# Expert rows are accumulated onto h by DMA and tiles are normalised inside the experts' loop, six blocks a turn

### What is the reference?

```python
    h = h + mix @ w_out[l]
    u2 = rms_norm(h, norm2_g[l])
    y = hierarchical_moe(u2.reshape(B * S, D), ...)      # top-1 group, then top-2 experts in it
    h = h + y.reshape(B, S, D)
return rms_norm(h, final_g)

# hierarchical_moe: rows of a token are computed in blocks of 128 of one expert
hid = jax.nn.silu(xblk @ w_gate[e]) * (xblk @ w_up[e])
yb = hid @ w_down[e]
y = yb.reshape(P, D) * row_w[:, None]
return jnp.zeros_like(xt).at[row_tok].add(y)
```

### What does the change do?

Each token now has three keys: its two experts and a bin. Seven bins are sets of tokens whose experts are all done after expert 7, 15, 23, 28, 29, 30 or 31; a third indirect DMA per tile of tokens scatters the token's number into its bin's list, and the two entries of the experts' lists carry the routing weight beside the number. `slots` and `dest` are gone. The plan computes, for each block of the loop, which tile of finished tokens (or none) it treats, and how many turns of four tiles remain for a tail. In the loop, with six blocks a turn in place of four, a block's rows are scaled by their weights as they leave PSUM, and an indirect DMA with an add accumulates them onto the rows of h in DRAM; each add waits until the one before has landed. Beside it a tile of finished tokens goes through a pipeline over three blocks: gather of h, square (ScalarE) and root (GpSimd), normalisation (VectorE) and indirect store of the output. Rows with a number of 4096 or more are skipped. Buffers for gathered rows of u are three in place of four, and the index of a block is loaded six blocks ahead. Weights of the expert after the next are loaded at the start of a run, where before it was the third next. `combine` is gone; what is unfinished after the loop goes through the tail.

```diff
+BINS_END = (7, 15, 23, 28, 29, 30, 31)
+BINS = len(BINS_END)
+NS = E + BINS + 1
+KEYS = TOP + 1
 NB = T * TOP // P + E - 1
-U_SHIFT = 2
-U_BLK = 1 << U_SHIFT
+U_BLK = 6
+U_MULT, U_SHIFT = 43, 8
...
+                if not isinstance(g, int):
+                    scatter(g, b - 2)
                     scatter_done(g, b - 2)
-                if t == 1:
-                    pool.wait_ge(lists_zero.sem, 16)
-                if t >= 1:
-                    scatter(g, b - 1)
             for b in range(2):
                 tile(0, b)
             with pool.Fori(1, NT // 2) as g:
                 for b in range(2):
                     tile(g, b)
+            scatter(NT // 2 - 1, 0)
             scatter_done(NT // 2 - 1, 0)
...
+                chained(v.tensor_tensor(slot[:, 2:3], slot[:, 0:1], slot[:, 1:2], ALU.max))
+                chained(v.tensor_scalar(slot[:, 2:3], slot[:, 2:3], -float(BINS_END[GROUPS - 1]), 0.0, ALU.add, ALU.max))
+                chained(v.tensor_scalar(slot[:, 2:3], slot[:, 2:3], gif[:, 0:1], float(E), ALU.add, ALU.add))
+                chained(v.tensor_tensor(hot[:], iota_e[:].unsqueeze(1).to_broadcast([P, KEYS, NS]),
+                                        slot[:, 0:KEYS].unsqueeze(2).to_broadcast([P, KEYS, NS]), ALU.is_equal))
+                chained(v.tensor_tensor(sel[:, 0], hot[:, 0], hot[:, 1], ALU.add))
+                chosen_done.by(v.tensor_tensor(chosen[:], sel[:, 0], hot[:, 2], ALU.add))
...
             chained(v.tensor_copy(col[:, ITERS:ITERS + 1], iters[:]))
             planned.by(v.tensor_copy(tab[:], col[:]))
-            sl = slots[:].rearrange("p t (s k) -> p t s k", k=TOP)
-            chained(v.tensor_copy(row[:].rearrange("p (t k) -> p t k", k=TOP), sl[:, :, 0]))
-            chained(v.tensor_tensor(big[:], row[:].unsqueeze(2).to_broadcast([P, NT * TOP, E]),
-                                    io[:].unsqueeze(1).to_broadcast([P, NT * TOP, E]), ALU.is_equal))
-            chained(v.tensor_tensor(big[:], big[:], start[:].unsqueeze(1).to_broadcast([P, NT * TOP, E]), ALU.mult))
-            chained(v.tensor_reduce(row[:], big[:], AX.X, ALU.add))
-            chained(v.scalar_tensor_tensor(out=dest[:], in0=row[:].rearrange("p (t k) -> p t k", k=TOP),
-                                           scalar=float(P), in1=sl[:, :, 1], op0=ALU.mult, op1=ALU.add))
...
+            for n, e in enumerate(BINS_END):
+                step.step(v.tensor_scalar(ready_at[:, n:n + 1], end[:, e:e + 1], float(ADDS_OPEN), None, ALU.add))
+            BT = slice(E, E + BINS)
+            chained(v.tensor_tensor_scan(tile_end[:], nb[:, BT], zero[:, 0:BINS], 0.0, ALU.add, ALU.add))
...
+            chained(v.tensor_scalar(shift[:], nb[:, BT], -float(P), float(LIST), ALU.mult, ALU.add))
+            chained(v.tensor_scalar(due[:], step_no[:, 0:NBLK], ready_at[:, 0:1], nb[:, E:E + 1], ALU.is_ge, ALU.mult))
+            for n in range(1, BINS):
+                chained(v.tensor_scalar(part[:, 0:NBLK], step_no[:, 0:NBLK], ready_at[:, n:n + 1],
+                                        nb[:, E + n:E + n + 1], ALU.is_ge, ALU.mult))
...
+            chained(v.tensor_tensor_scan(got[:, 1:], one[:], due[:], 0.0, ALU.add, ALU.min))
...
+            chained(v.tensor_scalar(t4[:, 0:1], col[:, ITERS:ITERS + 1], float(U_BLK), -float(UNFINISHED), ALU.mult, ALU.add))
...
         gu_hi, gu_lo = (sb(n, [P, 2, KD, 2 * F], F32R) for n in ("gu_hi", "gu_lo"))
         dn_hi, dn_lo = (sb(n, [P, 2, FC, D], F32R) for n in ("dn_hi", "dn_lo"))
         idx = [sb(f"idx{b}", [P, 1], I32) for b in range(U)]
-        xg = [sb(f"xg{b}", [P, D]) for b in range(U)]
...
+        xg = [sb(f"xg{b}", [P, D]) for b in range(RING)]
         x_hi, x_lo = (sb(n, [P, 2, KD, P], F32R) for n in ("x_hi", "x_lo"))
...
+        fg = sb("fg", [P, D])
+        cidx = [sb(f"cidx{b}", [P, 1], I32) for b in range(U)]
+        hb = [sb(f"hb{b}", [P, D]) for b in range(RING)]
...
             n_iter = iterations(sp)
             with sp.Fori(0, NI) as g:
                 with sp.If(g < n_iter):
                     for b in range(U):
-                        gathered[b].wait(sp, g, 0)
...
-                        sp.sem_inc(begun.sem, 1)
-                        y_stored[b].by(sp.dma_start(y_blocks[g * U + b], ys[:, b]))
                         load = planned(sp, g * U + b, LOAD, 1)
...
-                            sp.wait_ge(gu_lo_done.sem, run * GU_PARTS + 2 * GU_PARTS)
-                            sp.wait_ge(dn_lo_done.sem, run * DN_PARTS + 2 * DN_PARTS)
-                            sp.sem_inc(begun.sem, 1)
-                            expert = planned(sp, run + 3, NTH, E - 1)
+                            run = planned(sp, g * U + b, RUN, E - 3)
+                            sp.wait_ge(gu_lo_done.sem, run * GU_PARTS + GU_PARTS)
+                            sp.wait_ge(dn_lo_done.sem, run * DN_PARTS + DN_PARTS)
+                            sp.sem_inc(begun, 1)
+                            expert = planned(sp, run + 2, NTH, E - 1)
                             with sp.If(sp.snap(run % 2) == 0):
+                                load_weights(expert, 0)
+                            with sp.Else():
                                 load_weights(expert, 1)
-                            with sp.Else():
-                                load_weights(expert, 0)
-                        with sp.If(g * U + (n_iter * U + b) < NBLK):
-                            sp.dma_start(y_blocks[sp.snap((g * U + (n_iter * U + b)) % NBLK)], no_rows[:]
-                                         ).then_inc(filled.sem, 16)
-                        with sp.Else():
-                            sp.sem_inc(filled.sem, 16)
-            sp.wait_ge(raw_in[0].sem, 96)
-            sp.wait_ge(filled.sem, n_iter * (16 * U))
+                        y_added.wait(sp, g, b - 1)
+                        sp.sem_inc(begun, 1)
+                        load_slot(g * U + (b + RING), nxt)
...
+            zeroed = [*xg, *hb, ys, hss]
+            for t in zeroed:
+                pool.memset(t[:], 0.0).then_inc(const_ready.sem, 1)
...
+            def gather(b, q):
+                pool.sem_inc(begun, 1)
+                gathered[q].by(pool.indirect_dma_start(xg[q][:], None, u_rows, rows_of(idx[b]),
+                                                       bounds_check=T - 1, oob_is_err=False))
+            def gather_h(b, q):
+                pool.sem_inc(begun, 1)
+                h_in[q].by(pool.indirect_dma_start(hb[q][:], None, h_rows, rows_of(cidx[b]),
+                                                   bounds_check=T - 1, oob_is_err=False))
+            def store_out(b, q):
+                pool.sem_inc(begun, 1)
+                out_stored[q].by(pool.indirect_dma_start(out, rows_of(cidx[b]), hb[q][:], None,
+                                                         bounds_check=T - 1, oob_is_err=False))
+            def add_y(b):
+                pool.sem_inc(begun, 1)
+                y_added.by(pool.indirect_dma_start(h_rows, rows_of(slot[b]), ys[:, b % 2], None,
+                                                   compute_op=ALU.add))
+            def root(total, width, squared, n, added, done, g, b):
...
                     for b in range(U):
-                        idx_in[b].wait(pool, g, 1)
+                        idx_in[(b + RING) % U].wait(pool, g, (b + RING) // U)
                         turned.wait(pool, g, b - 1)
-                        gather(b)
+                        gather((b + RING) % U, b % RING)
+                        last = (b - 2) % RING
+                        root(hss[:, last:last + 1], 1, h_squared, b, eps_added, rooted, g, b)
+                        for n in range(2):
+                            y_taken[n].wait(pool, g, b)
+                        y_added.wait(pool, g, b)
+                        add_y((b - 1) % U)
+                        rows_in[b].wait(pool, g, 1)
+                        out_stored[b % RING].wait(pool, g, b // RING)
+                        gather_h(b, b % RING)
                         split = planned(pool, g * U + b, SPLIT, 1)
                         with pool.If(split):
                             run = planned(pool, g * U + b, RUN, E - 1)
                             split_dn_lo(run + 1, pool.snap((run + 1) % 2, min_val=0, max_val=1))
-            for b in range(U):
-                pool.wait_ge(gathered[b].sem, n_iter * 16 + 16)
-                pool.sem_inc(begun.sem, 1)
+                        h_scaled.wait(pool, g, b + 1)
+                        store_out((b - 2) % U, last)
...
+            with pool.Fori(0, NTI) as t:
+                with pool.If(t < n_tail):
+                    tidx_in.wait(pool, t, TAIL_U)
+                    t_stored.wait(pool, t, 0)
+                    pool.sem_inc(begun, 1)
+                    for b in range(TAIL_U):
+                        t_in.by(pool.indirect_dma_start(tail[b][:], None, h_rows, rows_of(tidx[b]),
+                                                           bounds_check=T - 1, oob_is_err=False))
```

(110 more changed lines are left out.)

369 lines of the change are left out of this document (165 added, 204 removed).

### Where does the old version spend its time?

The page is one execution under the profiler, slowest core; times in us unless marked ns, Lnnn a source line. Parts: engine busy times, 40 slices in busy tenths (PEclk is TensorE's granted clock), DMA queues, the critical chain, the costliest instruction groups (busy, mean ns, idle before and its releaser), DMA issues. The chain is left out here.

```text
span 2596.4 us, 47219 instructions
## 1 busy us (share of the span) xinstructions
PE 2165.6 (83%) x13933; PEld 1871.7 (72%) x13934; DVE 1481.4 (57%) x2589; ACT 1256.6 (48%) x2380; POOL 483.7 (19%) x428
## 2 busy tenths in 40 slices
PE   3999999999999948999999659899999999998000
PEld 3998899898899836788888547778777777876000
DVE  5675667776667755666666543434444344443667
ACT  5555555555555534455455334444544454453333
POOL 2000000000000011322222222222223223231553
PEclk9999999999999978999999869999999999999555
DMA  4100110100010125334334267766767566662998
GB/s 150 34 33 32 36 53 32 40 32 32 32 57 32 40 71 165 139 137 144 139 145 145 81 210 247 263 208 205 244 233 242 188 228 232 225 218 104 346 357 333
DMA packets 214814, 382.08 MB, mean 147 GB/s; under 512 B 29505, under 2 KB 146241, under 8 KB 214786
## 3 DMA queue, kind: packets, MB, share of 16 engines
q1 hardware_dynamic: 185826, 284.95, 31.3%
q0 software_dynamic: 24352, 80.02, 9.6%
q10 hardware_dynamic: 4608, 16.78, 1.6%
HBM read 263.68 MB, written 118.02 MB: 147 GB/s over the span
## 5 line engine op out<-in xcount | busy, mean ns | idle before, releaser
L106 PE MATMUL proj<-u_hi,w_lo 128*128 128x256 f32 x1792 | 524.2, 293 | 57.4 <-ACTq L422 28.4
L107 PE MATMUL proj<-u_lo,w_hi 128*128 128x256 f32 x1792 | 507.1, 283 | 0.0
L108 PE MATMUL proj<-u_hi,w_hi 128*128 128x256 f32 x1792 | 506.9, 283 | 0.0
L106 PEld LDWEIGHTS proj<-u_hi,w_lo 128*128 128x128 f32 x1792 | 343.4, 192 | 77.9 <-issue 53.4
L107 PEld LDWEIGHTS proj<-u_lo,w_hi 128*128 128x128 f32 x1792 | 343.7, 192 | 1.2
L108 PEld LDWEIGHTS proj<-u_hi,w_hi 128*128 128x128 f32 x1792 | 343.6, 192 | 0.0
L106 PE MATMUL gu<-gu_hi,x_lo 128*128 (+1 forms) x680 | 280.6, 413 | 10.0 <-DVE gu_lo L1536 6.9
L108 PE MATMUL gu<-gu_hi,x_hi 128*128 (+1 forms) x680 | 272.0, 400 | 0.0
L107 PE MATMUL gu<-gu_lo,x_hi 128*128 (+1 forms) x680 | 272.0, 400 | 0.0
L1384 POOL DMA_INDIRECT xg<-u_rows,idx x88 | 86.0, 978 | 622.6 <-DMA idx<-lists 604.7
L817 POOL MEMSET zeros<- 128x1056 int32 x1 | 1.0, 978 | 947.0 <-POOLq L114 947.0
(11 more groups left out here) (287 smaller groups left out, 4762.6 us busy)
## 6 DMA issues: line engine op xcount, KB each, us to landing
y_rows<-ys SPq DMA_DIRECT2D x84, 512.0 KB
gu_raw<-in_w_gate SPq DMA_DIRECT2D x32, 1024.0 KB, 5.6
gu_raw<-in_w_up SPq DMA_DIRECT2D x32, 1024.0 KB, 8.1
dn_raw<-in_w_down SPq DMA_DIRECT2D x32, 1024.0 KB, 10.1
xt<-in_x SPq DMA_DIRECT2D x34, 512.0 KB, 4.6
mt<-mixT SPq DMA_DIRECT2D x34, 512.0 KB, 4.5
x_tile<-in_x SPq DMA_DIRECT2D x34, 512.0 KB, 5.1
h_rows<-h_tile SPq DMA_DIRECT2D x32, 512.0 KB, 2.6
```

What stands on the lines that cost most here:

```text
L106: pe.matmul(out, w_lo, x_hi, start=first, stop=False)
L107: pe.matmul(out, w_hi, x_lo, start=False, stop=False)
L108: return pe.matmul(out, w_hi, x_hi, start=False, stop=last)
```

### What were the times without the change?

| what | value |
|---|---|
| median of three runs | 2601.48 us (2597.71 to 2604.17) |
| the profiled execution: span | 2596.4 us |
| busy over the span: TensorE, VectorE, ScalarE, GpSimd | 2165.6, 1481.4, 1256.6, 483.7 us |
| moved by DMA over the span | 382.08 MB, 147 GB/s |
| blocks of experts' rows stored | 84 |
| span after the last of the experts' loop | about 203 us |

### Faster or slower?

The kernel now needs 3.5% less time.

The changed kernel takes 2507.62 us (2506.05 to 2510.95, four runs), the one before 2599.6 us (2596.88 to 2604.17, four runs): a ratio of 0.9646, 95% interval 0.9633 to 0.966. The profiled execution has a span of 2504.6 us, 91.8 us under the 2596.4 us of before.

A forecast was written before the change was run, and what follows sets the result against it. TensorE was taken to bind the experts' loop; in the 203 us combine after it TensorE idles and DMA engines are 88% busy. Sum: 2601 - 129 + 8 + 3 + 5 + 35 = 2523 us, range 2465 to 2615.

The forecast's parts named there:

- The tail, two turns of four tiles, 74 us with the last accumulate in place of 203: After the loop: some 10 us of last accumulate plus 64 us for two turns replace the 203 us combine, saving 129 us.
- Thirty-five us for the loop: In the experts' loop: a charge of 35 us for later gathers and weights.
- Later gathers and weights: In the experts' loop: the reason given for the 35 us charged.
- Neither VectorE nor ScalarE binds: In the loop: 1.3 us more a block on VectorE, 1.2 on ScalarE, engines 44% and 47% busy, so neither binds.
- The traffic: In the loop: DMA engines also carry accumulates, reads of h and the output, guessed at about 85% busy.
- The way to the other side: chained accumulates set the pace at 12.5 us: In the loop: accumulates at 12.5 us each cost 200 us more in place of 35, about 2690 us; slower given 0.17.
- The output projection, 5 us more: In the output projection: the longer choice of experts adds perhaps 5 us.
- Ahead of the loop, 11 us: Ahead of the first gather: about 8 us of zeroed tiles, and 3 us of small VectorE steps in the plan.

### Why was the prediction right, and where its steps missed?

The main cause of the result is the end of the kernel: the combine, 205.5 us in which TensorE had nothing to do, gave way to a tail of two turns with 70.9 us. These 134.6 us exceed what the rest of the change costs, 35.4 us in the loop and 21.7 us ahead of it, while the output projection gave 14.3 us back. The forecast was 2523 us, the time 2507.6 us. That the two lie so close is in part luck: the forecast charged 5 us to the output projection, which gave back 14.3 us, and 11 us to the stretch ahead of the loop, which took 21.7 us, and these misses offset each other in part.

**The tail, two turns of four tiles, 74 us with the last accumulate in place of 203.** Right: two turns and 70.9 us, of which 12.0 us pass before the tail's first gather, 33.3 us in the first turn and 25.6 us in the second. One term was too large: the gathers landed in 4.2 us at the median, with the DMA engines 25% busy, and not in the 8.4 us of the combine, where they were 88% busy. The root and the issues of the stores on GpSimd, 1.05 us and 6 us a turn, had no term of their own. With no tile normalised in the loop the tail needed nine turns and 314.0 us, and the kernel took 2724.0 us, so the gain hangs on the normalising in the loop: with this tail, the adds alone would have lost.

**Thirty-five us for the loop.** The sum came out right (35.4 us), but it was a lump with no parts behind it, and its closeness is luck: it is a difference of two larger terms. With the pipeline of finished tiles left out, the loop took 816.9 us, 46 less than before: TensorE's waits for gathered rows, 30.7 us in the kernel before, were gone, and its matmuls took 19 us less (792.25 us of busy time before, 773.05 there). Which part of the change brought these 46 us, the adds in place of stores, six blocks a turn, indices loaded further ahead or the order of the weights, was not separated. The pipeline then costs 81 us.

**"Later gathers and weights".** The forecast gave these as the reason for the 35 us; half right. TensorE's waits for gathered rows fell, from 30.7 to 22.5 us. Weights did come late (25.7 us of waits on ScalarE). What grew were TensorE's waits ahead of the down product, from 2.9 to 26.7 us, and for VectorE's product `hid`, from none that the profile shows to 14.6 us.

**"Neither VectorE nor ScalarE binds".** Right by busy share (56% and 54%), wrong as an argument. Each works in order, and TensorE waits for single results. Without the normalisation in the loop, 1.28 us of work a block at the median, the loop was 22 us shorter. VectorE stood 85.8 us ahead of it for GpSimd's root, and the normalisation took 1612 ns on average there against the 1285 ns of the combine. Seven of the 82 make up that difference: two took 2.5 us and five 6.2 us, and all seven overlap GpSimd's subtraction for the weights' low parts, `dn_lo`; the other 75 took 1.27 to 1.29 us. GpSimd's accumulates suffered in turn: their issue took 2.32 us at the median, and 1.63 us with the normalisation left out. The Trainium skill, SBUF — State Buffer, "Who interferes with whom", says that a VectorE instruction with two SBUF inputs contends with a GpSimd instruction that reads SBUF; this trace agrees, with 6.2 us in place of 1.28 beside two such subtractions.

**The traffic.** The share of 85% was 84%. With all rows of h and of the output skipped in the loop and all instructions kept, the loop was 26 us shorter. Of the pipeline's 81 us this run and the one without the normalisation (22 us) explain at most 48, and not as a clean sum; how the remaining 33 divide among the square, GpSimd's issues and the late weights was not settled.

**The way to the other side: chained accumulates set the pace at 12.5 us.** It did not happen, but it was near. In the changed kernel a block takes 10.7 us, and GpSimd waited only 2.6 us in the whole loop for an accumulate before the next. With the pipeline left out a block takes 9.7 us, and there GpSimd waited 268.8 us for them, 42 times; from one to the next that waited for it passed 7.0 to 12.1 us. With the expert weights loaded at their old moment it waited 71.3 us, and those intervals were 10.6 to 12.4 us, close to the 12.5 us that the forecast feared. The Trainium skill, DMA: Bandwidth & Descriptors, "Rules for kernel authors", asks that an accumulating DMA wait for the semaphore of an earlier one on the same bytes, and the kernel does; the traces show the price of that wait and not what happens without it. With the pipeline left out the adds stay, and TensorE's waits were under 9 us in all.

**The output projection, 5 us more.** This step missed, in its sign: the stage took 14.3 us less. GpSimd's scatters moved one turn later, and its folded squares no longer came late to TensorE. With three scatters in their old place the stage took 69.6 us more than in the changed kernel, 55.3 us more than in the kernel before, and the kernel 2570.2 us. The prediction had no term for that move; what the longer choice of experts costs by itself was not measured.

**Ahead of the loop, 11 us.** The forecast had 8 us of zeroed tiles and 3 us of small steps in the plan. Undersized: it was 21.7 us. The timeline of GpSimd shows all three terms, first one line of the kernel before and then the changed kernel.

```profile
1486.26 0.20 POOL L1151 MEMSET ones_p<- 128x128 bf16 x1 [6.79 <-POOLq L676]
```

```profile
1465.57 0.97 POOL L856 DMA_INDIRECT lists<-entry,at  x1 [0.30 <-issue]
1477.56 0.20 POOL L1180 MEMSET ones_p<- 128x128 bf16 x1 [11.02 <-POOLq L679]
...
1501.49 0.20 POOL L1472 MEMSET idn_m<- 128x128 f32 x1 [22.16 <-POOLq L1148]
...
1502.20 2.73 POOL L1479 MEMSET xg<- 128x1024 f32 x3
1504.88 2.74 POOL L1479 MEMSET hb<- 128x1024 f32 x3
1507.56 1.80 POOL L1479 MEMSET ys<- 128x2048 f32 x1
...
1510.71 1.07 POOL L1492 DMA_INDIRECT xg<-u_rows,idx  x1 [1.00 <-POOL slot L1484]
```

From VectorE's last copy of the output projection to the plan's matmul it took 6.4 us more, a term that the prediction did not have: behind the copy stand three scatters and not two, and GpSimd's idle time behind the last of them, where the code waits for their landing, was 11.02 us against 6.79. The plan took 6.6 us more from its matmul on and not 3, and the zeroed tiles with what follows them to the first gate matmul 8.7 us, where 8 were forecast.

**What the weights' order does.** The prediction named late weights, and had no term for where the load stands in SyncE's order of waits. Loading the third next expert again, behind a wait for the split, cost 60 us of loop (kernel 2571.5 us), with TensorE's waits for gathered rows at 67.5 us in place of 22.5; the new rule in the kernel before cost 78 us (2676.5 us), since SyncE reaches the load there only behind the wait for the block's rows; and loading one block earlier in the new kernel cost 34 us (2546.7 us), with those waits at 47.0 us. What decides is where the load stands in SyncE's order of waits, and what its 3 MB run into.

### What carries over to other kernels?

A stage in which the bounding engine is idle is worth its whole length when its work moves under a stage that this engine bounds, less what the moved work delays there; price that by the results that the bounding engine waits for, in the order in which the helpers produce them, and not by their busy shares. Where one in-order queue issues bulk loads and small index loads, every wait in its sequence is a wait of all that follows, and gathers issued beside a bulk load land late: 8.5 us after the issue in one case, where the median in the changed kernel was 5.2 us. A good place for a load in one kernel can be a bad one in the next: here the same rule gained 60 us in one and lost 78 in the other. Where GpSimd both feeds TensorE and issues indirect transfers that wait for another engine, a turn later can be the better place for them: here that place was worth 69.6 us.

### What did the runs show of the hardware?

An indirect accumulate of 128 rows of 4 KB onto DRAM kept GpSimd for 2.32 us at the median in the changed kernel (1.59 to 2.54), against 1.04 us for a gather of u; with VectorE's normalisation left out of the loop the median was 1.63 us. With the whole pipeline left out, 7.0 to 12.1 us passed from the start of one to the start of the next that waited for it.

In the loop of six blocks a turn the instruction queue moved 71 packets (0.58 MB), in the loop of four a turn 2 packets. The run without the pipeline had 71 as well, and with 816.9 us the shortest loop of all; what these packets cost, if anything, was not measured.

After a wait of 4.4 us TensorE ran for 2.7 us at a granted clock of 0.50 (1.2 GHz), the lower of its two levels, so a wait costs more than its length. Across the loop its busy time was 773.05 us at a granted clock of 1.00 with the pipeline left out and 797.90 us at 0.98 with it, for the same number of matmuls.
